# Modulation blocks in eight buffers, latents' tokens and their squares moved, queries of B in tiles of 128

### What is the reference?

```python
def modulation(cond, w_mod, b_mod):
    m = jax.nn.silu(cond) @ w_mod + b_mod          # (1024) @ (1024, 6144) per layer
    return jnp.split(m[..., None, :], 6, axis=-1)

def rmsnorm(x, g):
    return x * lax.rsqrt(jnp.mean(x * x, axis=-1, keepdims=True) + NORM_EPS) * g

# in even_mixer (layer 0)
    q_a, k_a, v_a, cq, ckv, kpe = jnp.split(h @ w_in, SPLIT_E, axis=-1)
    q_b = (rmsnorm(cq, g_cq) @ w_uq).reshape(B, T, N_HEADS_B, QK_NOPE + QK_ROPE)   # 8 heads, 64 + 32
    ckv = rmsnorm(ckv, g_ckv)
    kv = (ckv_all @ w_ukv).reshape(B, tk, N_HEADS_B, QK_NOPE + V_DIM_B)

# in trunk
    sh1, sc1, g1, sh2, sc2, g2 = modulation(cond, W['w_mod'][l], W['b_mod'][l])
    h = rmsnorm(x, W['g_mix_norm'][l]) * (1 + sc1) + sh1
    x = x + g1 * o
    h = rmsnorm(x, W['g_ffn_norm'][l]) * (1 + sc2) + sh2
    x = x + g2 * conv_ffn(h, ...)
```

### What does the change do?

- Modulation blocks 0 to 7 get eight buffers (`wm8`, three of them the old `wm`), and their loads are asked for at once, without a wait and ahead of `wkv`. From block 8 on the three buffers turn as before.
- The issue order of the weights is now blocks 0 to 7, `wkv`, `wq`, `wukv`, `wuq`. The latents' first two chunks are asked for when `wkv` has landed; POOL waits for both before it asks for blocks 8 to 10 and `woute`.
- The squares of these two chunks are made by POOL into a tile `sqw` of its own, behind those issues; PE sums them in the old place, and ACT's 16 squares are gone.
- Blocks 8 to 10 are multiplied after these sums, where blocks 8 to 11 came ahead of them; the attention's units carry blocks 11 to 18 in place of 12 to 19, and block 19 goes to the latents' stage.
- The prompt's queries of B come as four tiles of two heads' 64 rows each and two tiles of four heads' 32 rotary rows, 18 matmuls of 128 columns of weights in place of 24 with 64 and 24 with 32; their evictions are 16 copies of 64 or 32 rows in place of 8 of 96.

```diff
--- before.py
+++ after.py
@@ -257,6 +257,7 @@
         ld_rope = [sig("ld_rope%d" % i) for i in range(4)]
         ld_ctx = sig("ld_ctx")
         ld_wm = [sig("ld_wm%d" % i) for i in range(3)]
+        ld_w8 = [sig("ld_w8%d" % i) for i in range(8)]
         ld_wq, ld_wkv, ld_wuq, ld_wukv, ld_woe = (sig("ld_wq"), sig("ld_wkv"), sig("ld_wuq"), sig("ld_wukv"),
                                                   sig("ld_woe"))
@@ -274,6 +275,7 @@
 
         n_sq, n_mm, n_rs, n_mul, n_out, n_msk = (sig("n_sq"), sig("n_mm"), sig("n_rs"), sig("n_mul"),
                                                  sig("n_out"), sig("n_msk"))
+        w_sq, w_mm = sig("w_sq"), sig("w_mm")
 
         r_sq, r_mm, r_rs = sig("r_sq"), sig("r_mm"), sig("r_rs")
         rp_g, rp_done = sig("rp_g"), sig("rp_done")
@@ -302,6 +304,7 @@
         xTp = mem.alloc("xTp", [8, TP], F32)
         xTs = mem.alloc("xTs", [8, TS], F32)
         wm = [mem.alloc("wm%d" % i, [8, 256], BF16) for i in range(3)]
+        wm8 = list(wm)
 
         def cst(name, a=None, b=None):
             lo, hi = CL[name]
@@ -318,18 +321,24 @@
         def mod_load(k):
             l, blk = MODS[k]
-            if k >= 3:
-                G.wait_ge(mod_mm.sem, k - 2)
-            G.dma_start(out=wm[k % 3][:], in_=d_wmod[l, blk]).then_inc(ld_wm[k % 3].sem, ld_wm[k % 3].dma())
+            if k >= 8:
+                G.wait_ge(mod_mm.sem, k - 7 if k < 11 else k - 2)
+            w, sg = (wm8[k], ld_w8[k]) if k < 8 else (wm[(k - 8) % 3], ld_wm[(k - 8) % 3])
+            G.dma_start(out=w[:], in_=d_wmod[l, blk]).then_inc(sg.sem, sg.dma())
 
         def mod_pe(k, h):
-            T.wait_ge(ld_wm[k % 3].sem, 16 * (k // 3 + 1))
+            w = wm8[k] if k < 8 else wm[(k - 8) % 3]
+            if k < 8:
+                T.wait_ge(ld_w8[k].sem, 16)
+            else:
+                T.wait_ge(ld_wm[(k - 8) % 3].sem, 16 * ((k - 8) // 3 + 1))
             room(h)
             for m in range(2):
                 for kc in range(8):
-                    i = T.matmul(banks[h.b][:, m * 2:m * 2 + 2], wm[k % 3][:, kc, m * 128:(m + 1) * 128],
+                    i = T.matmul(banks[h.b][:, m * 2:m * 2 + 2], w[:, kc, m * 128:(m + 1) * 128],
                                  siluc[:, kc, :], start=(kc == 0), stop=(kc == 7))
             i.then_inc(mod_mm.sem, mod_mm.one())
 
@@ -414,10 +423,10 @@
             T.matmul(banks[N.h.b][:, 0:N.n], onesb[:], sqr[g % 4][:, 0:N.n], start=(c == 0), stop=(c == 7)
                      ).then_inc(n_mm.sem, n_mm.one())
 
-        def norm_rstd(N):
+        def norm_rstd(N, done=None):
 
             n = N.n
-            A.wait_ge(n_mm.sem, N.g[7] + 1)
+            A.wait_ge(*(done or (n_mm.sem, N.g[7] + 1)))
             if N.slot in rs_users:
                 A.wait_ge(n_mul.sem, rs_users[N.slot].mul_done)
             A.activation(N.rs[:, 0:n], banks[N.h.b][:, 0:n], AF.Ln, bias=epsb[:, 0:1], scale=1.0 / 1024).then_inc(N.h.empty, 1)
@@ -492,18 +501,19 @@
         wuq = mem.alloc("wuq", [3, 1024], BF16)
         woute = mem.alloc("woute", [8, 1024], BF16)
         hTp = mem.alloc("hTp", [8, TP], BF16)
-        for k in range(3):
+        wm8 += [mem.alloc("w8%d" % i, [8, 256], BF16) for i in range(3, 8)]
+        for k in range(8):
             mod_load(k)
         G.dma_start(out=wkv[:], in_=d_wkv).then_inc(ld_wkv.sem, ld_wkv.dma())
-        for k in range(3, 8):
-            mod_load(k)
         G.dma_start(out=wq[:], in_=d_wq).then_inc(ld_wq.sem, ld_wq.dma())
+        G.dma_start(out=wukv[:], in_=d_wukv).then_inc(ld_wukv.sem, ld_wukv.dma())
+        G.dma_start(out=wuq[:], in_=d_wuq).then_inc(ld_wuq.sem, ld_wuq.dma())
+        Y.wait_ge(ld_wkv.sem, 16)
         for ci in range(2):
             a, b, kb = CHUNKS[ci]
-            Y.wait_ge(mod_mm.sem, 4 + 2 * ci)
             Y.dma_start(out=xTs[:, :, a:b], in_=d_xc[ci]).then_inc(ld_xc[ci].sem, ld_xc[ci].dma())
-        G.dma_start(out=wukv[:], in_=d_wukv).then_inc(ld_wukv.sem, ld_wukv.dma())
-        G.dma_start(out=wuq[:], in_=d_wuq).then_inc(ld_wuq.sem, ld_wuq.dma())
+        for ci in range(2):
+            G.wait_ge(ld_xc[ci].sem, 16)
         for k in range(8, 11):
             mod_load(k)
         G.dma_start(out=woute[:], in_=d_woute).then_inc(ld_woe.sem, ld_woe.dma())
@@ -514,6 +524,15 @@
         A.wait_ge(gm_done.sem, 1)
         A.wait_ge(mod_add.sem, 8)
         norm_apply(NP, 0, 0, 0, hTp)
+        mem.free(*["w8%d" % i for i in range(3, 8)])
+
+        sqw = mem.alloc("sqw", [8, TS], BF16)
+        G.wait_ge(mod_mm.sem, 8)
+        for ci in range(2):
+            a, b, kb = CHUNKS[ci]
+            G.wait_ge(ld_xc[ci].sem, 16)
+            for c in range(8):
+                G.tensor_tensor(sqw[:, c, a:b], xTs[:, c, a:b], xTs[:, c, a:b], ALU.mult).then_inc(w_sq.sem, w_sq.one())
 
         Qap = mem.alloc("Qap", [4, TP], BF16)
         Qbp = mem.alloc("Qbp", [8, TP], BF16)
@@ -549,7 +568,11 @@
         gx_.h = hold(ring(), told=False)
         hkb += [hold(ring(), readers=2) for m in range(2)]
         hvb = [hold(ring()) for t in range(4)]
-        hub = [hold(ring()) for h in range(8)]
+
+        hn, hpq = [], []
+        for g in range(2):
+            hn += [hold(ring()), hold(ring())]
+            hpq.append(hold(ring()))
 
         def p_lin(h, w, c0, rows):
             room(h)
@@ -603,14 +626,12 @@
                 ins.then_inc(hvb[t].full, 1)
             T.wait_ge(ld_wuq.sem, 16)
             T.wait_ge(hx[2].empty, hx[2].done)
-            for h in range(8):
-                room(hub[h])
-                for kc in range(3):
-                    T.matmul(banks[hub[h].b][0:64, :], wuq[:, kc, h * 64:h * 64 + 64], cqp[:, kc, :], start=(kc == 0), stop=(kc == 2))
-                for kc in range(3):
-                    ins = T.matmul(banks[hub[h].b][64:96, :], wuq[:, kc, 512 + h * 32:544 + h * 32], cqp[:, kc, :],
-                                   start=(kc == 0), stop=(kc == 2))
-                ins.then_inc(hub[h].full, 1)
+            for g in range(2):
+                for h, c0 in ((hn[2 * g], 256 * g), (hn[2 * g + 1], 256 * g + 128), (hpq[g], 512 + 128 * g)):
+                    room(h)
+                    for kc in range(3):
+                        ins = T.matmul(banks[h.b], wuq[:, kc, c0:c0 + 128], cqp[:, kc, :], start=(kc == 0), stop=(kc == 2))
+                    ins.then_inc(h.full, 1)
 
         def p_scalar():
             square_act(gk_, 0, TP)
@@ -634,9 +655,14 @@
             for m in range(4):
                 A.wait_ge(hkb[m].full, hkb[m].at)
                 A.copy(Kbp[0:64, 2 * m, :], banks[hkb[m].b][0:64, :]).then_inc(hkb[m].empty, 1)
-            for h in range(0, 8, 2):
-                A.wait_ge(hub[h].full, hub[h].at)
-                A.copy(Qbp[0:96, h, :], banks[hub[h].b][0:96, :]).then_inc(hub[h].empty, 1)
+            for m in (0, 2):
+                A.wait_ge(hn[m].full, hn[m].at)
+                A.copy(Qbp[0:64, 2 * m, :], banks[hn[m].b][0:64, :])
+                A.copy(Qbp[0:64, 2 * m + 1, :], banks[hn[m].b][64:128, :]).then_inc(hn[m].empty, 1)
+            A.wait_ge(hpq[1].full, hpq[1].at)
+            for j in range(4):
+                ins = A.copy(Qbp[64:96, 4 + j, :], banks[hpq[1].b][32 * j:32 * j + 32, :])
+            ins.then_inc(hpq[1].empty, 1)
 
         def p_vector():
             V.memset(Vap[:, :, 64:128], 1.0)
@@ -676,9 +702,15 @@
                 V.wait_ge(hvb[t].full, hvb[t].at)
                 V.tensor_copy(Vbp[:, t].rearrange("p m (b d) -> p m b d", d=64)[:, :, 0:3:2, :],
                               banks[hvb[t].b].rearrange("p (m b d) -> p m b d", m=4, b=2)).then_inc(hvb[t].empty, 1)
-            for h in range(1, 8, 2):
-                V.wait_ge(hub[h].full, hub[h].at)
-                V.tensor_copy(Qbp[0:96, h, :], banks[hub[h].b][0:96, :]).then_inc(hub[h].empty, 1)
+            for m in (1, 3):
+                V.wait_ge(hn[m].full, hn[m].at)
+                V.tensor_copy(Qbp[0:64, 2 * m, :], banks[hn[m].b][0:64, :])
+                V.tensor_copy(Qbp[0:64, 2 * m + 1, :], banks[hn[m].b][64:128, :]).then_inc(hn[m].empty, 1)
+                if m == 1:
+                    V.wait_ge(hpq[0].full, hpq[0].at)
+                    for j in range(4):
+                        ins = V.tensor_copy(Qbp[64:96, j, :], banks[hpq[0].b][32 * j:32 * j + 32, :])
+                    ins.then_inc(hpq[0].empty, 1)
 
         def p_sync():
             Y.wait_ge(hk.empty, hk.done)
@@ -864,16 +896,24 @@
         units += prompt_units(4, lambda m, half, a, b: Qbp[0:96, 2 * m + half, a:b],
                               lambda m, half, a, b: Kbp[0:96, 2 * m + half, a:b],
                               lambda m, t, half: Vbp[:, t, m, 64 * half:64 * half + 128], SC_B, lambda m: OTp[:, 4 + m, :],
-                              lambda m: [(hub[2 * m].empty, hub[2 * m].done), (hub[2 * m + 1].empty, hub[2 * m + 1].done),
+                              lambda m: [(hn[m].empty, hn[m].done), (hpq[m // 2].empty, hpq[m // 2].done),
```

(22 more changed lines are left out.)

### What does the profiler show before the change?

The page is one execution under the profiler, slowest core; times in us unless marked ns, Lnnn a source line. Parts: engine busy times, 40 slices in busy tenths (PEclk is TensorE's granted clock), DMA queues, the critical chain, the costliest instruction groups (busy, mean ns, idle before and its releaser), DMA issues.

```text
span 1478.4 us, 24858 instructions; the slowest of 8 cores (1468.8 to 1478.4 us)
## 1 busy us (share of the span) xinstructions
PE 1278.7 (86%) x7509; PEld 622.5 (42%) x7509; DVE 701.3 (47%) x1253; ACT 801.0 (54%) x1320; POOL 67.4 (5%) x129
## 2 busy tenths in 40 slices
PE   1676678588999989979999999989699988999996
PEld 0323344232222333345555555545233355666542
DVE  0334656437223322258666631157755548566422
ACT  2445456456999989946333321164766637344211
POOL 1000010000000000010111000000000000110000
PEclk9985798778999999999999999989655598999998
DMA  9994330323100000074888543550000000994002
GB/s 185 190 185 81 85 59 1 100 86 58 37 1 1 1 1 1 1 123 78 148 144 141 94 81 70 96 101 1 1 1 1 1 1 13 165 166 72 1 25 89
DMA packets 27722, 99.37 MB, mean 67 GB/s; under 512 B 4624, under 2 KB 8112, under 8 KB 26064
## 3 DMA queue, kind: packets, MB, share of 16 engines
q0 software_dynamic: 19568, 74.76, 30.7%
q1 hardware_dynamic: 8032, 23.02, 5.1%
HBM read 165.37 MB, written 5.83 MB: 116 GB/s over the span
## 4 chain that ended last, share of the span: by engine, by line
PE 78%; DVE 8%; issue 6%; DMA 4%; ACT 3%; DVEq 0%; SPq 0%; ACTq 0%; POOL 0%; POOLq 0%
PE ps L1439 22%; PE ps L747 13%; PE ps L759 12%; PE ps L1519 12%; PE ps L931 4%; PE ps L1017 4%; PE ps L414 2%; DMA wm<-w_mod 2%; PE ps L558 2%; PE ps L1619 1%; DVE ot L822 1%; PE ps L1258 1%; PE ps L332 1%; DMA xTp<-xp 1%; PE ps L988 1%
## 5 line engine op out<-in xcount | busy, mean ns | idle before, releaser
L785 ACT ACTIVATE pt<-ps 128x772 bf16<-128x772 f32 (+7 forms) x496 | 354.0, 741 | 72.0 <-PE ps L759 62.5
L1439 PE MATMUL ps<-h2s,wup 128*128 128x387 bf16 (+3 forms) x1408 | 200.6, 299 | 1.6 <-DVE actT L1490 1.1
L1454 ACT ACTIVATE ct<-ps,consts 128x512 f32<-128x512 f32 (+2 forms) x132 | 88.4, 671 | 190.9 <-PE ps L1439 163.8
L1439 PE MATMUL ps<-h2p,wup 128*128 128x512 bf16 x704 | 164.6, 388 | 5.3 <-DMA wup<-w_up_r 2.2
L1439 PEld LDWEIGHTS ps<-h2s,wup 128*128 128x128 bf16 x1408 | 135.4, 97 | 61.3 <-issue 2.6
L1479 DVE SCALAR_TENSOR_TENSOR ct<-ps,consts,ct 128x510 f32<-128x510 f32 (+3 forms) x132 | 81.4, 616 | 103.2 <-ACT ct L1454 101.9
L818 DVE COPY rt<-ps 64x386 f32<-64x386 f32 (+1 forms) x24 | 14.5, 606 | 200.9 <-PE ps L747 200.8
L1439 PEld LDWEIGHTS ps<-h2p,wup 128*128 128x128 bf16 x704 | 69.1, 99 | 87.2 <-issue 14.4
L1519 PE MATMUL ps<-actT,wdn 128*128 128x386 bf16 (+1 forms) x528 | 99.3, 343 | 0.0
L407 ACT ACTIVATE sqr<-xTs 128x386 bf16<-128x386 f32 (+2 forms) x72 | 35.3, 511 | 104.0 <-DVE xTs L902 96.4
L1482 DVE SCALAR_TENSOR_TENSOR ct<-ps,consts,ct 128x510 f32<-128x510 f32 (+3 forms) x132 | 81.5, 617 | 14.5 <-DVE ct L1479 0.9
(11 more groups left out here) (214 smaller groups left out, 1673.5 us busy)
## 6 DMA issues: line engine op xcount, KB each, us to landing
wup<-w_up_r POOLq DMA_DIRECT2D x44, 512.0 KB, 7.4
wm<-w_mod POOLq DMA_DIRECT2D x24, 512.0 KB, 9.5
wmx<-w_mod POOLq DMA_DIRECT2D x24, 512.0 KB, 7.1
wdn<-w_down_r POOLq DMA_DIRECT2D x8, 704.0 KB, 8.2
wdx<-w_down_r POOLq DMA_DIRECT2D x8, 704.0 KB, 17.7
woute<-w_out_e POOLq DMA_DIRECT2D x2, 2048.0 KB, 29.7
xc<-xc SPq DMA_DIRECT2D x2, 2048.0 KB, 8.2
xTs<-xc SPq DMA_DIRECT2D x2, 1544.0 KB, 49.6
```

The lines of the kernel that those rows point to most:

```text
L785: A.activation(pt[t % 6][:nk, :, a:b], ps[:nk, h.b:h.b + 2, a:b], AF.Exp, scale=un["scale"]).then_inc(h.empty, 1)
L1439: ins = T.matmul(banks[h.b][:, 0:c1 - c0], wup[q % 4][:, kc, w0:w0 + 128], U["h"][:, kc, c0:c1], start=(kc == 0), stop=(kc == 7))
L1454: A.activation(ct[i % 4][:, 0:v1 - v0], banks[hg.b][:, s_:s_ + v1 - v0], AF.Identity, bias=cb[:, jj:jj + 1], scale=cw[:, jj, 1:2]).then_in ...
```

### How long did it take before?

| | |
|---|---|
| measured, median of 3 runs | 1480.68 us (1479.73 to 1482.47) |
| profiled execution, span of its slowest core | 1478.4 us |
| spans of the 8 cores | 1468.8 to 1478.4 us |
| PE busy | 1278.7 us, 86% |
| ACT busy | 801.0 us, 54% |
| DVE busy | 701.3 us, 47% |
| POOL busy | 67.4 us, 5% (129 instructions) |
| DMA, mean over the span | 67 GB/s, 99.37 MB |

### What did the forecast say?

Up to the first attention exponential, DMA was taken to bound the kernel, then PE's in-order queue. Attention 18 us earlier, perhaps 2 us given back, about 16 us overall, gave 1464 us, range 1454 to 1475 us.

### What happened to the run time?

Change in run time: -0.98%.

The changed kernel takes 0.9902 of the time of the kernel before, with a 95% interval of 0.9887 to 0.9917. That is 14.5 us of 1480.68 us, with 12.3 to 16.7 us as the interval. Its runs lie at 1461.46, 1468.57 and 1469.11 us; the profiled execution is the first, with a span of 1460.3 us against 1478.4 us. (A fourth run, in which one die was slower than the other, is left out.)

A forecast was written before the change was run, and what follows sets the result against it.

The forecast's parts named there:

- the wait for block 11: Ahead of the attention: the 5.4 us wait goes; block 11, asked for late, and block 19 may give 2 us back.
- POOL's squares: Before the attention: begin about 76 us, at twice ACT's 512 ns end near 92 us, and that wait ends last.
- The projections' start: After blocks 0 to 7 load: 6.2 MB take 33 to 34 us, so projections start about 12 us earlier than 54.3.
- The forecast's counterweight: Weight loads sharing the rate with the latents' tokens: wq may come 5 to 8 us late for its matmuls.
- The queries: Eight heads' queries on PE: 18 matmuls cost 4.6 us in place of 12.2, saving 7.6 us.
- The sum: Attention starts about 97 us, 18 us earlier; 2 us may be given back; later stages shift whole, about 16 us.
- The forecast's landings: Loads at 185 to 190 GB/s: prompt and eight blocks take 33 to 34 us; about 14 MB landed at 73 us.

### Why the direction and the size came out as predicted, and why one step failed

The forecast was 1464 us, 16.7 us faster; the ratio of 0.9902 means 14.5 us. The direction and the size came out as forecast, the size in part by luck: the attention gained more than forecast, 24 us in place of 18, and 11 us in place of 2 were lost behind its start. So one step failed by 10 us, and errors the other way made up for a part of it.

The mark used below is the start of the prompt's output projection, as the median over the 8 cores. "Blocks" are those of the modulation weights.

**The main cause of the gain is two parts of the change together.** Block 11 of the modulation weights is multiplied at almost the same moment in both kernels: at 105.8 us before and 104.8 us after (medians of the 8 cores). What changed is which work stands behind it. Before, PE waited for block 11 and then did the latents' norm sums, with ACT's squares in step; the attention's first matmul came at 115.3 us. After, the sums and the attention's start lie ahead of that wait, and the attention starts at 91.3 us. Two runs show that this takes both the shift of the blocks (block 11 behind the sums, inside the attention's first unit) and the rest (buffers, order of the loads, squares on POOL, queries' tiles):

| output projection starts (median of 8 cores) | blocks as before | blocks shifted |
|---|---|---|
| the rest as before | 169.6 us | 166.3 us |
| the rest as changed | 165.5 us | 156.7 us |

The shift alone gives 3.3 us, the rest alone 4.1 us, both 12.9 us: 5.5 us are there only with both. Without the rest, the projections end so late that block 11 is asked for at 107.9 us; without the shift, the sums wait for it until 106 us (each on the slowest core of its run).

**What took gain back: the wait for block 11, 12 us where the forecast had 2.** This is the step that failed. The forecast said that the wait of 5.4 us for this block would go, and that block 11, "asked for late", might cost 2 us together with block 19. It grew to 12.0 us on the slowest core and 12.4 in the median. The block was asked for at 90.9 us, behind POOL's squares, which ended at 89.3 us, and behind the multiplication of block 8, which ended at 90.4, and the 2048 KB of `woute`, asked for at 76.2 us on the same queue, were still under way (they landed at 100.7 us); it landed 13.1 us later, with the DMA engines 98% busy and PE at work for 1.23 of 13 us. With `woute` asked for behind blocks 11 to 13 the block landed after 7.2 us, and the wait for it was 5.5 us (median). The wait did not vanish, though: block 14 then took 21.9 us, PE waited 7.1 us for it (median), and the output projection started only 1.9 us earlier. With block 11 in a buffer of its own, asked for ahead of the squares, and `woute` behind block 14, the output projection started at 150.2 us against 156.7, and the kernel took 0.9813 of the time before; these two edits were not tried apart.

The Trainium skill, "DMA: Bandwidth & Descriptors", section "Two DMAs through the same engine are not ordered", says that descriptors of one queue on one DMA engine start in order. The traces agree as far as they show it: a 512 KB block took 7.2 us with nothing large ahead of it and 21.9 us behind the 2048 KB of `woute`.

**The projections' start: forecast 12 us earlier, measured 5.0 (medians).** The forecast read 54.3 us as the start of the projections. That piece of the chain lies inside the first tile, whose matmuls had been following the normed chunks one at a time; the first record of a matmul with `wkv` shows it. The tile's rows of before and of after:

```profile
L558 PE MATMUL ps<-hTp,wkv x32: 379/406/631, 49.3 to 61.5; 128*128 128x512 bf16 x24, 128*32 128x512 bf16 x8
```

```profile
L581 PE MATMUL ps<-hTp,wkv x32: 379/379/631, 45.3 to 54.0; 128*128 128x512 bf16 x24, 128*32 128x512 bf16 x8
```

On these two cores the start moved from 49.3 to 45.3 us and the first matmul with `wq` from 64.0 to 56.5; the medians of the 8 cores are 50.5 to 45.5 and 64.7 to 57.2. Blocks 0 to 7 were all in at 38.3 us, not at 33 to 34, and what ended last was `wkv`, at 45.0 us, which the forecast did not have on the path. The rate of the forecast held, 183 GB/s from 0 to 38.3 us, but 7.02 MB had moved by then and not 6.2, as 0.25 MB of other loads and the first part of the next weights were among them. The forecast's counterweight, `wq` 5 to 8 us late for its matmuls, did not come: one core had a wait of 0.4 us for it, the others none. With the latents' tokens asked for without waiting for `wkv` (at 26.8 and 32.8 us), the projections started 3.2 us later and the output projection 1.4 us later, so this part is a small one.

**The queries: 7.6 us forecast, 8.1 us measured on PE, 0.4 us at the mark.** The 18 matmuls took 4.05 us in place of 12.2; the forecast had 4.6 us for them (18 of 0.25 us would be 4.5). But with the old tiles put back the output projection started only 0.4 us later (157.1 against 156.7 us): PE waited for POOL's squares and then for block 11, and the saved time went there. In the kernel before, the same tiles alone moved the output projection by 3.0 us, since the wait for block 11 grew from 6.4 to 9.7 us.

**POOL's squares: forecast 76 to 92 us, measured 76.7 to 89.3.** The start and the place on the path were right, and the size was 3.8 us too long. A square took 820 ns and not twice ACT's 512:

```profile
L535 POOL TENSOR_TENSOR sqw<-xTs x16: 818/820/867, 76.7 to 88.5; 128x386 bf16<-128x386 f32 x16
```

The row gives minimum, median and maximum in ns. The Trainium skill, "GPSIMD Engine Reference", section "3.1 Elementwise — side-by-side cycle accounting", has 4497 ns for an f32 `tensor_tensor` add with N=2048, by which 386 elements are an estimated 848 ns; the trace's 820 ns, for a multiplication with a bf16 output, is near it. PE summed each square as it came, so that behind the last one stood one sum of 0.48 us and blocks 8 to 10 of 1.47 us, and the first exponential began 2.6 us after POOL's end, where the forecast had 5: at 91.9 us and not at 97. At the mark this part, too, was worth little: with the squares on ACT and the queries' old tiles, the attention began 8.5 us later and the output projection 1.7 us later.

**The sum.** Forecast were 18 us at the attention's start, 2 given back, 16 at the end. The 18 were counted from 115.4 us, which is the start of the second exponential; the first began at 114.5. Measured were 24 at the attention's first matmul and 12.9 at the output projection (medians). The stages behind shifted nearly whole: in the profiled executions the mean over the 8 cores gained 13.3 us at the output projection, 14.5 at the last down-projection matmul of layer 0 (964 us before), and 17.3 at the end. No run shows what adds these few us behind the mark. The 14.5 us of the timed runs are 1.6 more than the mark shows, within their interval of 12.3 to 16.7. The profiled execution of the changed kernel is its fastest, and its two other runs are 7 to 8 us longer, so the 18.1 us between the two profiled spans overstate the gain. Differences of a few us between kernels are therefore read here from the mark in the traces, and only roughly from the ratios.

### What carries over to other kernels?

Before adding up savings on a compute engine, find the next load that it will wait for, when that load is asked for and how many bytes stand ahead of it on its queue: here 8 us less matmul time moved the mark by 0.4 us. Work that does not need a late load belongs ahead of the wait for it; here the same landing time of one block cost more or less by what stood behind it. When a large transfer with a late deadline is put behind small urgent ones, look at the first small one that now stands behind it.

### What did the runs show of the hardware?

The page's GB/s of a full set of DMA engines depended on what they moved, since the profile counts a load that is cast from f32 to bf16 by its bf16 bytes: a block of 128 x 8 x 256 stands there with 512 KB. With the share at 0.98 in each window, the engines moved 288 GB/s from 60 to 74 us, when the latents' f32 tokens on SP's queue made most of the bytes, and 159 to 162 GB/s from 74 to 104 us, when nearly all were weights being cast. The queues' rows for 60 to 74 us, then for 91 to 104 us, then the memory's row for the whole run (packets, MB, share of the engines; q1 is SP's, q0 is POOL's queue):

```profile
q1 hardware_dynamic: 2182, 3.55, 79.6%
q0 software_dynamic: 93, 0.47, 18.1%
...
q0 software_dynamic: 304, 2.11, 98.3%
...
HBM read 165.37 MB, written 5.83 MB: 117 GB/s over the span
```

Counted twice on q0, as f32 bytes read, the two windows come to an estimated 321 and 325 GB/s, worked out from these rows: (3.55 + 2 x 0.47) MB in 14 us, and 2 x 2.11 MB in 13 us. The whole run bears this way of counting out: of the 99.37 MB that the page counts, 74.76 are on q0 and 23.02 on q1; twice the first and once the second, less the 5.83 MB written, are 166.7 MB, and 165.37 MB were read. So a landing is estimated more safely from the bytes read than from a rate that the page shows for another mix of loads. The forecast's landings, from 185 to 190 GB/s for everything, came out 4 to 5 us early for blocks 0 to 7 and 1 us early for the tokens (73 against 74.0 us).

The Trainium skill, "Trainium Kernel Development and Optimization", section "Key Constraints", says that DMAs from SP's, ACT's and POOL's queues all run on the same 16 engines and interleave. The trace agrees: from 60 to 74 us both queues moved bytes, and the tokens took 49.6 us to land in the kernel before (median of two loads, asked for at 32.6 and 38.4 us amid the weights), and 26.3 us in the changed one.
